# Attention units of a decoder layer: the pipeline made one unit deeper, with buffers moved from SiLU temporaries to probabilities

**Profile.** How to read it: one execution, slowest core, us unless ns; L and a number is a source line. 1 busy time by engine, 2 the same in 40 slices (tenths; PEclk the granted TensorE clock), 3 DMA queues, 4 the chain that set the end, 5 groups by cost and what they waited for, 6 DMA issues and landing times.

```text
span 2916.4 us, 45183 instructions; the slowest of 8 cores (2883.6 to 2916.4 us)
## 1 busy us (share of the span) xinstructions
PE 2387.8 (82%) x13976; PEld 1186.1 (41%) x13976; DVE 1192.2 (41%) x2394; ACT 890.9 (31%) x2186; POOL 389.3 (13%) x806
## 2 busy tenths in 40 slices
PE   4779996989989998888899564768786987897996
PEld 1335442444444444444454232323343443444453
DVE  2314342454454544543543135342434444444442
ACT  1112221452443433533443252221312131224210
POOL 1000012111111101133442111010001001000100
PEclk9979998999999999999999776668898999999998
DMA  7993577446545445266686824454674426153432
GB/s 165 221 225 117 166 210 175 164 122 199 165 137 186 137 131 165 100 153 172 141 175 165 191 79 106 118 165 132 181 168 163 161 88 224 55 184 102 162 136 87
DMA packets 102994, 444.12 MB, mean 152 GB/s; under 512 B 20624, under 2 KB 33552, under 8 KB 67696
## 3 DMA queue, kind: packets, MB, share of 16 engines
q1 hardware_dynamic: 66896, 320.74, 32.5%
q0 software_dynamic: 35872, 120.51, 21.2%
HBM read 438.84 MB, written 94.97 MB: 183 GB/s over the span
## 4 chain that ended last, share of the span: by engine, by line
PE 61%; DMA 14%; DVE 7%; issue 7%; ACT 6%; POOL 2%; SPq 1%; DVEq 0%; ACTq 0%; POOLq 0%
PE ps L1212 23%; PE ps L1232 14%; PE ps L1248 3%; PE ps L2280 3%; PE ps L2326 3%; DVE arena L1554 2%; DMA wscr<-arena 2%; DMA arena<-w_gu 2%; DMA arena<-w_d 2%; DMA o_kv<-arena 2%; DMA arena<-wscr 2%; ACT arena L1510 2%; PE ps L1198 1%; PE ps L1347 1%; PE ps L1219 1%
## 5 line engine op out<-in xcount | busy, mean ns | idle before, releaser
L1212 PE MATMUL ps<-arena 128*128 128x512 bf16 x4224 | 990.5, 393 | 31.6 <-DMA arena<-w_gu 24.1
L1212 PEld LDWEIGHTS ps<-arena 128*128 128x128 bf16 x4224 | 418.2, 101 | 530.7 <-issue 106.0
L1232 PE MATMUL ps<-arena 128*128 128x512 bf16 x2200 | 498.2, 386 | 12.1 <-DMA arena<-w_d 11.8
L1568 DVE SCALAR_TENSOR_TENSOR arena<-arena,ps 128x512 f32<-128x512 f32 x264 | 181.3, 687 | 573.7 <-ACT arena L1424 573.7
L1232 PEld LDWEIGHTS ps<-arena 128*128 128x128 bf16 x2200 | 215.4, 99 | 270.8 <-issue 32.6
L1424 ACT ACTIVATE arena<-ps 128x512 f32<-128x512 f32 x264 | 158.2, 599 | 479.7 <-PE ps L1212 479.6
L1554 DVE SCALAR_TENSOR_TENSOR arena<-arena 128x1024 bf16<-128x1024 f32 (+1 forms) x136 | 174.0, 1280 | 215.0 <-POOL arena L1740 214.7
L1510 ACT ACTIVATE arena<-ps,arena 128x256 bf16<-128x256 f32 x384 | 176.8, 473 | 260.9 <-DVE arena L1659 260.7
L1411 ACT ACTIVATE arena<-arena 128x1024 bf16<-128x1024 f32 x136 | 143.4, 1056 | 228.3 <-DVE arena L2504 62.3
L1574 DVE TENSOR_TENSOR arena<-ps,arena 128x512 bf16<-128x512 f32 x264 | 182.2, 690 | 71.0 <-PE ps L1212 62.1
L1198 PE MATMUL ps<-arena 128*128 128x128 bf16 x952 | 82.7, 237 | 155.2 <-DVE arena L1554 155.0
(11 more groups left out here) (206 smaller groups left out, 2269.6 us busy)
## 6 DMA issues: line engine op xcount, KB each, us to landing
arena<-wscr SPq DMA_DIRECT2D x186, 1024.0 KB, 6.0
wscr<-arena SPq DMA_DIRECT2D x42, 1024.0 KB, 10.1
arena<-w_gu POOLq DMA_DIRECT2D x22, 1024.0 KB, 11.1
arena<-wscr SPq DMA_DIRECT2D x20, 768.0 KB, 4.5
arena<-xo SPq DMA_DIRECT2D x17, 512.0 KB, 10.6
hs<-arena POOLq DMA_DIRECT2D x17, 512.0 KB, 7.0
arena<-hs SPq DMA_DIRECT2D x17, 512.0 KB, 6.7
y<-arena POOLq DMA_DIRECT2D x17, 512.0 KB, 4.7
```

The costliest lines, as they stand in the source:

```text
L1212: ins = e.matmul(self.ps[f.i][:, 0:512], lhsT=wv[:, w, k, col], rhs=self.uT1[:, k, 0:512], start=(k == 0), stop=(k == 7))
L1232: ins = e.matmul(self.ps[f.i][:, :], lhsT=self.hT[:, s.f0 + k, x * 128:(x + 1) * 128], rhs=wv[:, k, :], start=(s.part == 0 and k == 0), st ...
L1568: e.scalar_tensor_tensor(out=t[:, 0:512], in0=t[:, 0:512], scalar=1.0, in1=self.ps[g.i][:, :], op0=ALU.add, op1=ALU.mult).then_inc(self.fr ...
```

**Starting point.**

- time, median of 3 runs (lowest to highest): 2929.8 us (2928.39 to 2933.04)
- profiled execution, its own time / span of its slowest core (1): 2917.95 us / 2916.4 us
- TensorE matmuls busy: 2387.8 us (82% of the span)
- VectorE / ScalarE / GpSimd busy: 1192.2 (41%) / 890.9 (31%) / 389.3 us (13%)
- chain that ended last: TensorE 61%, DMA 14%, VectorE 7%, issue 7%, ScalarE 6%
- granted clock of TensorE, core 1: 0.917

**Reference program.**

```python
def band_attn(q, k, v, steps):
    ...
    sc = jnp.einsum('nbqkgd,nbjkd->nbkgqj', qb, kk, preferred_element_type=jnp.float32) * ATTN_SCALE
    ...
    lse = jax.nn.logsumexp(sc, axis=-1)
    p = jnp.exp(sc - lse[..., None]).astype(v.dtype)
    o = jnp.einsum('nbkgqj,nbjkd->nbqkgd', p, vv, preferred_element_type=jnp.float32)

def cross_attn(h, mem_k, mem_v, norm_g, w_q, w_o):
    ...
    sc = jnp.einsum('nshd,nmhd->nhsm', q, mem_k, preferred_element_type=jnp.float32) * MEM_SCALE
    p = jax.nn.softmax(sc, axis=-1).astype(mem_v.dtype)
    o = jnp.einsum('nhsm,nmhd->nshd', p, mem_v, preferred_element_type=jnp.float32)

def decoder_layer(x, pos, attn_a, attn_b, mem_k, mem_v, ffn1, mix, cross, ffn2):
    h = swiglu_half(x, *ffn1)
    ...
    h = h + (jax.nn.sigmoid(g_a) * branch_a + jax.nn.sigmoid(g_b) * branch_b) @ w_out
    h = h + cross_attn(h, mem_k, mem_v, *cross)
    h = swiglu_half(h, *ffn2)
```

**Patch.** A slot now lists the V step of the unit three back (two before), the S step of the next unit, and the T step of the unit two back (one before). P has three buffers; `tmp`, the float32 temporaries of SiLU in the SwiGLU, has two in place of three, which makes the room. PT stays at two buffers and `ost` (row maxima, sums and outputs) at four. The cross attention has one more slot, and the transposes of its outputs (`mt`) and two loads of the dilation-16 stage come one slot later.

```diff
-        self.tmp = [c(2560, F32) for _ in range(3)]
+        self.tmp = [c(2560, F32) for _ in range(2)]
+        P2 = c(2048)
...
-        self.P = [c(2048) for _ in range(2)]
+        self.P = [c(2048) for _ in range(2)] + [P2]
...
-        s.old = self.gus[s.n - 3].last if s.n >= 3 else None
+        s.old = self.gus[s.n - 2].last if s.n >= 2 else None
...
-        u.P_old = self.seq[u.n - 2].T if u.n >= 2 else None
+        u.P_old = self.seq[u.n - 3].T if u.n >= 3 else None
...
     def attn(self):
 
-        t, v = self.at_T, self.at_V
+        v, t = self.at_V, self.at_T[0]
         if v:
             self.plan_V(v)
-        self.at_V = t
-        self.at_T = None
-        if self.queue:
-            u = self.queue.pop(0)
+        u = self.queue.pop(0) if self.queue else None
+        if u:
             self.plan_S(u)
-            self.at_T = u
         if t:
             self.plan_T(t)
+        self.at_V, self.at_T = t, [self.at_T[1], u]
...
-        if x >= 3:
-            self.plan_mt(b.cu[x - 3])
+        if x >= 4:
+            self.plan_mt(b.cu[x - 4])
...
-        for x in range(11 if b.c == 3 else 7):
+        for x in range(12 if b.c == 3 else 8):
             if f == 16 + x // 2:
                 self.plan_cross(b, x)
...
-            if k in (6, 10):
+            if k in (7, 11):
                 self.plan_v16(k // 4 + 1)
...
-        P = self.P[u.n % 2]
+        P = self.P[u.n % 3]
...
-        t = self.tmp[s.n % 3]
+        t = self.tmp[s.n % 2]
```

More of the change, by code:

```diff
@@ L548, in attn @@
     def attn(self):
-        t, v = self.at_T, self.at_V
+        v, t = self.at_V, self.at_T[0]
         if v:
             self.plan_V(v)
-        self.at_V = t
-        self.at_T = None
-        if self.queue:
-            u = self.queue.pop(0)
+        u = self.queue.pop(0) if self.queue else None
+        if u:
             self.plan_S(u)
-            self.at_T = u
         if t:
             self.plan_T(t)
+        self.at_V, self.at_T = t, [self.at_T[1], u]
     def attn_open(self):
-        return len(self.queue) + (self.at_T is not None) + (self.at_V is not None)
+        return len(self.queue) + sum(u is not None for u in self.at_T + [self.at_V])
     def plan(self):
@@ L569, in plan @@
         self.nkvb = self.ncc = 0
-        self.at_T = self.at_V = None
+        self.at_T, self.at_V = [None, None], None
         self.xfree = [(i, []) for i in range(XS)]
@@ L1502, in act_S @@
         u = s.u
-        P, ost = self.P[u.n % 2], self.ost[u.os]
+        P, ost = self.P[u.n % 3], self.ost[u.os]
         if u.P_old:
```

**Estimate beforehand.** TensorE, taking its steps in order, was taken to set the time through its waits beside the attention slots; 12.4 + 2.8 + 7 = 22 us at most, half staying as 12 us, gave 2918 us, range 2902 to 2932 us.

**Effect.** The edit saved 0.69% of the run time.

The changed kernel takes 2911.1 us in the median of four executions against 2931.4 us, a ratio of 0.9931 with a 95% interval of [0.9904, 0.9957]: 20 us faster.

A forecast was written before the change was run, and what follows sets the result against it.

The forecast's parts named there:

- V's waits for the copies of T stay as they are: Dilation-16 units: V's waits of 15.3 us for ScalarE's copy and 9.3 us for VectorE's copy were to remain.
- the first SwiGLU gives nothing: First SwiGLU, which holds most prompt units: the prediction counted no gain there.
- T no longer waits for the exponentials, 12.4 + 2.8 us: T, two slots behind its scores, stops waiting: 12.4 us in the second SwiGLU, 2.8 us among the dilation-16 units.
- in the cross attention the waits of even units, copied by VectorE, are 1.6 us each, which saves about 7 us: Cross attention: six ScalarE-copy waits, 16.3 us, become six VectorE-copy waits costing 9.3 us, saving about 7 us.
- half of the 22 us stays, 12 us: Whole kernel: of 22 us at most, some returns as other waits of TensorE's in-order queue; 12 us remains gained.
- a slot mostly covers the stores of `ost`: Stores of `ost` start one slot later and take 2.5 us to land, which a slot should mostly cover.
- two SiLU temporaries are enough: SwiGLU: two temporaries should be enough, since the product two chunks back is long done.
- the way to a slower kernel: Last 12 dilation-16 units: row maxima wait 2.5 us each for stores, 30 us, ending at 2948 us; slower outcome 0.14.

**Why the prediction was right, and where not.**

It said 12 us faster, 2918 us. The kernel took 2911.1 us against 2931.4 us (ratio 0.9931, [0.9904, 0.9957]), and 0.9944 when it was run again. Direction and size were right; most of the gain came from a place that the prediction had put at nothing.

**The main cause of the measured outcome** is the deeper pipeline in the prompt attention, and there the first SwiGLU. With it alone, the mean span of the cores fell by 11.9 us, and by 8.2 us when that kernel was run a second time. With the deeper pipeline in the cross attention alone it fell by 3.6 us, and with the changed buffers alone by 1.7 us. All of the change gave 14.4 us. Part of the prompt's lead is the granted clock, 0.9253 with the prompt alone deeper and 0.9225 with the cross attention alone, beside 0.9234 before. At equal clock, an estimate from how the span moved with the clock between executions of one kernel, the prompt's depth is worth 6 to 8 us, that of the cross attention about 5, and both 13.

**That V's waits for the copies of T stay as they are, and that the first SwiGLU gives nothing.** This step failed. In the dilation-16 units V's waits rose from 24.6 to 28.8 us, so that with T's 2.8 us gone the sum still went up, from 27.4 to 28.8 us. The first SwiGLU, where most prompt units stand, was put at nothing without a reason. T never waited there, before or after. What shrank were other waits of the same in-order queue, on the mean of the eight cores: V's wait for ScalarE's copy from 20.7 to 16.4 us, the wait of S for ScalarE to empty its bank from 2.9 to 0.3, and that of S for the SiLU product from 10.2 to 8.6. In all, TensorE's waits there fell from 71.7 to 64.1 us, which fits the about 8 us that this stretch gained (4.5 us shorter, with 16 matmuls of 3.5 us more in it), and the waits lay at 63.3 to 65.4 us in the other three profiles with the deep prompt and the old engines, against 71.1 to 71.7 with the old depth. Here, on core 1 from 540 to 1,280 us, are the rows of the kernel before and then of the kernel after, for S (L1329, after L1328) behind the SiLU product (L1574, after L1573) and behind ScalarE (L1535):

```profile
PE ps L1329 <- DVE arena L1574: 10.4, 6, 2.0
...
PE ps L1329 <- ACT arena L1535: 2.9, 2, 1.5
```
```profile
PE ps L1328 <- DVE arena L1573: 8.6, 5, 2.1
```

Each single wait is 2 us or less; the gain is a sum of small ones, which a reading of the longest waits passes over. On this core V's wait for the copy did not fall (20.1 to 20.6 us); on the other seven it did, to between 14.0 and 17.1 us.

V's wait for that copy goes with the engine that copies in a slot, and not with the distance. One slot more of depth changes which engine copies T in a given slot, exchanging the two engines changes it too, and doing both puts it back. Here it is on core 5, from 540 to 1,280 us, V (L1387) behind ScalarE's copy (L1526) with the changed buffers alone, after the change, with the two engines exchanged at the old depth, and with the depth and the exchange:

```profile
PE ps L1387 <- ACT arena L1526: 21.4, 16, 1.9
PE ps L1387 <- ACT arena L1526: 14.0, 10, 2.1
PE ps L1387 <- ACT arena L1526: 16.0, 12, 2.0
PE ps L1387 <- ACT arena L1526: 23.1, 16, 2.1
```

Over the whole of the first SwiGLU and on the mean of the cores these waits are 20.3, 16.4, 16.3 and 22.4 us.

**That T no longer waits for the exponentials, 12.4 + 2.8 us.** Right as a wait, wrong as a gain. These waits vanished, but for 0.8 us. In the dilation-16 units V's waits grew as T's went, and their sum rose by 1.4 us.

**That in the cross attention the waits of even units, copied by VectorE, are 1.6 us each, which saves about 7 us.** The pairing did shift to even units, but their waits are 19.9 us over seven, 2.8 us each, as long as the ones they replaced. The price of 1.6 us had been borrowed from the dilation-16 units, which have no SwiGLU work beside them. In the second SwiGLU the copy stands in VectorE's queue behind the work of the chunk. On core 1 after the change, TensorE (T is L1346, V L1380) and then VectorE (its copy of T is L1675):

```profile
2092.40 0.61 PE L1346 MATMUL ps<-arena 128*128 128x128 bf16 x8 [0.27 <-ACT arena L1509]
2098.09 1.01 PE L1380 MATMUL ps<-arena 128*128 128x128 bf16 x8 [5.09 <-DVE arena L1675]
```
```profile
2094.56 0.69 DVE L1567 SCALAR_TENSOR_TENSOR arena<-arena,ps 128x512 f32<-128x512 f32 x1 [3.94 <-ACT arena L1423]
2095.35 0.69 DVE L1573 TENSOR_TENSOR arena<-ps,arena 128x512 bf16<-128x512 f32 x1
2095.96 1.28 DVE L1658 TENSOR_REDUCE arena<-ps 128x2 f32<-128x512 f32 x2
2097.16 0.68 DVE L1675 COPY arena<-ps 128x1024 bf16<-128x1024 bf16 x1
```

T is done at about 2,093 us. VectorE, idle for 3.94 us for the tanh of the chunk, then makes the two SiLU products and the row maxima, and copies T only at 2,097.2 us; V waits 5.09 us. Behind the last cross scores the deeper pipeline made the tail longer, from 9.4 to 12.7 us of waits. So the cross attention's depth was worth 2.0 us against the buffers alone (standard error 1.9), about 5 us at equal clock, and not the 19 us of these two terms.

**That half of the 22 us stays, 12 us.** The sum fitted, its parts did not, and that is luck: most of what was counted came back, and about 8 us were won where nothing was counted.

**That a slot mostly covers the stores of `ost`, and that two SiLU temporaries are enough.** Both were right. The wait of the row maxima for the store, absent before, is 4.9 us in all in three waits on core 1, on VectorE, against the 30 us that the way to a slower kernel had counted. The kernel with the changed buffers alone was not slower (0.9981, [0.9955, 1.0006]).

**What stays open.** How much of the prompt's gain is the distance between the steps, and how much the engine that copies in a slot, is not told apart. With the engines exchanged between odd and even units the measured gain was all but lost: -2.5 us in place of -8.2 us for the prompt alone, -1.5 us in place of -14.4 us for both. But those kernels ran at a lower clock: 0.9220 against 0.9242 with the prompt alone deeper, and 0.9200 with both deeper against 0.9235 for the kernel before, timed beside it. The exchange alone, at the old depth, gave 2.5 us at a clock of 0.9201, an estimated 9 us at equal clock. So most of what the exchange cost was clock, and why the clock is granted less with it was not found. Which of the fixed pieces of work beside a slot makes one assignment better is only argued from the rows of waits.

**What to carry to other kernels.**

A wait taken out of an in-order queue is a gain only if the next item is ready: price the next wait on that queue, with the work that the helping engine has in front of it at that place, and not with the price of the same instruction in a quieter stage. Add up the many short waits of a stage as well as the few long ones, and compare them on all cores, since one core and the slowest of eight can both mislead by as much as the effect. When work alternates between two engines, a shift by one slot also changes which engine works beside what; try both assignments before the depth gets the credit, and look at the granted clock of each before a difference of some microseconds is put down to waits. Before stretches of two kernels are compared, count their instructions: a chunk that moved across the border looks like time won.

**What the runs showed of the hardware that was not expected.**

The granted clock differed between kernels of the same work. On one chip its mean over the cores and executions was 0.9234 and 0.9235 for the kernel before in two timings, 0.9253 and 0.9242 with the prompt alone deeper, 0.9239 with the buffers alone, 0.9237 after the change, 0.9225 with the cross attention alone deeper, and 0.9220 with the prompt deeper and the engines exchanged there. On another chip it was 0.9235 before, and 0.9201 and 0.9200 with the engines exchanged at the old and at the new depth. The standard errors are 0.0002 to 0.0008, so the loss with the exchange is clear; 0.001 of the clock is about 3 us of this span. One profile of each is too little to place such a loss: two kernels with the same plan for the first SwiGLU lost 15.8 and 21.8 us to the clock there.

In the profile of the kernel before there are pieces at a granted clock of 0.81, between the 0.5 and the 1.0 of all others, which none of the later profiles has (core 1; the columns are the stretch and its length, the busy time of TensorE, of its weight loads, VectorE, ScalarE and GpSimd, then the granted clock, DMA share and GB/s):

```profile
1826.00:1841.00 15.00, 13.82 (x53) 5.54 (x51) 5.22 (x8) 2.30 (x4) 2.02 (x5) 0.81 0.93 244
```

They lie at about 1,800 us and later, on four of the eight cores (80, 81, 135 and 136 us in all), which is about 54 us a core in the mean and up to about 10 us of clock (54 times 0.19) in that one profile. The matmuls of 512 columns confirm them: they start 263 ns apart there, against 216 ns at 1.0 and 427 ns at 0.5. Such a profile makes a comparison by stage harder: from the first cross scores to the end, before and after differ by 6.3 us, and 5.2 us more was lost to the clock there before (108.1 against 102.9).
